# The order of the query tiles in a fused attention and cache compression stage

**Trace summary.** One profiled execution on the slowest core, in us unless ns is written; L12 is line 12 of the kernel. 1 busy time (PEld: TensorE's weight loads), 2 busy tenths in 40 slices (PEclk: granted clock), 3 DMA queues, 4 the chain that ended last, 5 costly groups with the idle time before them and its releaser, 6 DMA issues. The chain is left out here.

```text
span 2258.5 us, 35786 instructions
## 1 busy us (share of the span) xinstructions
PE 2017.6 (89%) x13417; PEld 1873.9 (83%) x13417; DVE 987.7 (44%) x2164; ACT 661.8 (29%) x1419; POOL 49.7 (2%) x89
## 2 busy tenths in 40 slices
PE   3987989886799999999776999999999999999885
PEld 3976868665688888888655999999999999999885
DVE  6223743215355555554556453332233322335545
ACT  4211511220334444443443333320122101213442
POOL 2000000000000000000000000000000000000000
PEclk9988999897799999999997999999999999999998
DMA  3110022224211112211336111111111111111112
GB/s 117 37 38 1 0 66 65 79 87 136 97 44 39 38 43 76 70 29 39 104 104 221 47 38 47 46 47 43 41 46 46 46 47 47 46 35 42 54 36 85
DMA packets 117380, 133.91 MB, mean 59 GB/s; under 512 B 16313, under 2 KB 97234, under 8 KB 116186
## 3 DMA queue, kind: packets, MB, share of 16 engines
q1 hardware_dynamic: 107866, 124.69, 17.6%
q10 hardware_dynamic: 9408, 7.88, 1.1%
HBM read 121.18 MB, written 15.53 MB: 61 GB/s over the span
## 5 line engine op out<-in xcount | busy, mean ns | idle before, releaser
L321 PE MATMUL banks<-normed_high,dense_high 128*128 128x344 f32 x1248 | 401.0, 321 | 13.6 <-DVE ple_result L2326 11.2
L322 PE MATMUL banks<-normed_low,dense_high 128*128 128x344 f32 x1248 | 398.8, 320 | 0.0
L323 PE MATMUL banks<-normed_high,dense_low 128*128 128x344 f32 x1248 | 398.7, 319 | 0.0
L321 PEld LDWEIGHTS banks<-normed_high,dense_high 128*128 128x128 f32 x1248 | 234.7, 188 | 16.7 <-DVE ple_result L2326 13.2
L321 PE MATMUL banks<-xn_high,dense_high 128*128 128x344 f32 x720 | 234.4, 326 | 11.1 <-DVEq L307 11.1
L303 ACT ACTIVATE dense_high<-dense_raw 128x1024 fp32r<-128x1024 f32 (+2 forms) x91 | 89.2, 981 | 527.6 <-PE banks L323 497.4
L322 PEld LDWEIGHTS banks<-normed_low,dense_high 128*128 128x128 f32 x1248 | 234.5, 188 | 0.3 <-issue 0.2
L323 PEld LDWEIGHTS banks<-normed_high,dense_low 128*128 128x128 f32 x1248 | 234.7, 188 | 0.0
L322 PE MATMUL banks<-xn_low,dense_high 128*128 128x344 f32 x720 | 233.0, 324 | 0.0
L323 PE MATMUL banks<-xn_high,dense_low 128*128 128x344 f32 x720 | 232.8, 323 | 0.0
L1279 PE MATMUL banks<-cache_high,compress_w_high 128*128 128x256 f32 x512 | 153.5, 300 | 12.6 <-DVE cache_low L1511 12.6
(11 more groups left out here) (362 smaller groups left out, 3661.8 us busy)
## 6 DMA issues: line engine op xcount, KB each, us to landing
dense_raw<-in_w_gate_up SPq DMA_DIRECT2D x44, 512.0 KB, 3.7
kv_a<-in_cache_cmp SPq DMA_DIRECT2D x256, 64.0 KB, 1.9
key_slot<-in_slc_k SPq DMA_DIRECT2D x128, 64.0 KB, 1.8
dense_raw<-in_w_down SPq DMA_DIRECT2D x16, 512.0 KB, 3.5
value_slot<-in_slc_v SPq DMA_DIRECT2D x80, 64.0 KB, 1.8
x_chunk<-in_x SPq DMA_DIRECT2D x8, 516.0 KB, 3.7
h<-in_x SPq DMA_DIRECT2D x1, 4128.0 KB, 13.9
out_y<-result SPq DMA_DIRECT2D x8, 516.0 KB, 3.0
```

The source lines that it names most:

```text
L321: self.nc.tensor.matmul(out, self.high[:, s, k], high[:, k, cols(g)], start=k == 0, stop=False)
L322: self.nc.tensor.matmul(out, self.high[:, s, k], low[:, k, cols(g)], start=False, stop=False)
L323: last = self.nc.tensor.matmul(out, self.low[:, s, k], high[:, k, cols(g)], start=False, stop=k == n - 1)
```

**Old kernel.**

| | us |
|---|---|
| median of 3 runs | 2249.94 (2248.28 to 2250.41) |
| the profiled execution | 2260.24 |
| its span in the trace | 2258.5 |
| PE busy | 2017.6 (89%) |
| DVE busy | 987.7 (44%) |
| ACT busy | 661.8 (29%) |
| units 0 to 47, with compression | about 612 to 1060 |
| units 48 to 63, without | about 1060 to 1172 |

**Reference program.**

```python
SEQ, DEC_BATCH, PAST_LEN, WINDOW = 1024, 8, 2048, 512
N_HEADS_NSA, N_KV_HEADS, HEAD_DIM, GQA_GROUP = 8, 2, 64, 4
CMP_BLOCK, CMP_STRIDE, CMP_HIDDEN, SEL_BLOCK, SEL_TOPK = 32, 16, 256, 64, 16

def compress_kv(kv, pos, w1, w2):
    ...
    h_lo = jnp.einsum('bnschd,csdf->bnchf', halves + posh[0][:, :, None, :], w1h[:, 0])
    h_hi = jnp.einsum('bnschd,csdf->bnchf', halves + posh[1][:, :, None, :], w1h[:, 1])
    hid = jax.nn.silu(h_lo[:, :-1] + h_hi[:, 1:])
    return jnp.einsum('bnchf,cfd->bnchd', hid, w2)

def hybrid_layer(...):
    ...
    kv_blocks = compress_kv(kvc_all, cmp_pos, cmp_w1, cmp_w2)
    o_cmp, p_cmp = compressed_attention(q_a, kv_blocks, qpos)
    top_idx, sel_ok = select_blocks(p_cmp, qpos, kvs_all.shape[1])
    o_slc = selected_attention(q_a, kvs_all, top_idx, sel_ok, qpos)
    o_win = window_attention(q_a, kv_ext, win_kpos, qpos, win_prefix.shape[1])
    o_nsa = (gate_a[:, :, 0] * o_cmp + gate_a[:, :, 1] * o_slc + gate_a[:, :, 2] * o_win)
    ...
```

**Change tried.** Units 0 to 47, which carry the compression, are now tiles 5, 0, 4, 1, 3, 2 of all four groups. Units 48 to 63 are tiles 7 and 6 of the four groups. Nothing else is edited; the work is the same in total.

```diff
+    short = [(g, i) for g in range(GQA) for i in (5, 0, 4, 1, 3, 2)]
     units = []
-    for g in range(GQA):
-        for i in (7, 0, 6, 1, 5, 2, 4, 3):
-            first = max(0, i - WINDOW // P)
-            units.append((g, i, "slc", 0, i + 1))
-            units.append((g, i, "near", first, i + 1 - first))
+    for g, i in short + [(g, i) for g in range(GQA) for i in (7, 6)]:
+        first = max(0, i - WINDOW // P)
+        units.append((g, i, "slc", 0, i + 1))
+        units.append((g, i, "near", first, i + 1 - first))
     return units
```

**Outcome.** The kernel now needs 1.7% more time.

The changed order is slower: 2289.55 us median (2286.8 to 2292.75, four runs) against 2250.18 us, a ratio of 1.0173 with a 95% interval of 1.0152 to 1.0193, or 39 us.

A forecast was written before the change was run, and what follows sets the result against it. TensorE was taken to bound the compressed stretch. Net -29 us there and +40 us in the tail sum to +11, less some 2 or 3 for a slightly better clock: 2258 us, between 2245 and 2269.

The forecast's parts named there:

- Moved work: 34 key tiles move from the compressed stretch to the tail: 35 us less TensorE work there, 35 (38 at clock 0.92) more here.
- The wait for the value bank: In the compressed stretch, idle time at the single value bank grows from 19.0 to 25 us, with 32 short units instead of 24.
- The tail: Last 16 units, without compression: 40 us longer, idle staying at 1.66 us a unit, 27 us against 25.
- The other side: Long units cover most of the tail's chain: idle 8 us, full clock, tail 123 us, thus 2232 us; faster by over 0.2%: 0.17.

**Why the forecast had the direction and missed the size.**

The forecast was 2258 us, at most 2269; the kernel took 2289.55 us, 39 us more than before where 8 had been forecast.

**The main cause.** The work that moved costs about the same in either place. What the change adds is waiting at two places, and both times TensorE waits for something that stands too far back in VectorE's program. Under the compression it is the weighing of the older unit: with the weighing ahead of VectorE's share of the compression, the stretch became 46.0 us shorter in the changed order and 27.5 us in the old one, so the change added 18.5 us there. In the tail it is the copy of the transposed probabilities: with the copy ahead of the weighing, the tail became 19.6 us shorter in the changed order and 9.6 us in the old one, so the change added 10.0 us there. With 3.4 us for the moved work this makes the 31.9 us by which the stage grew. The times say the same, less sharply: the weighing first took 2.09% of before's time off the changed order (ratio to before 1.0173 to 0.9964) and 1.25% off the old one (to 0.9875), a difference of 0.84% or 19 us; the copy first took 1.16% and 0.31% off, again 0.85% or 19 us. With the intervals combined each of these is known to about 10 us, so which of 10 and 19 us is nearer for the tail stays open. The two edits together were not run; in the changed order each left the other stretch as it was (157.1 us of tail, 442.1 us of stretch). The 7 to 8 us of the 39 that lie outside the 31.9 are not located.

**Moved work (forecast: 35 us less in the stretch, 35 to 38 us more in the tail).** About right. With the waits for the bank taken out, the stretch took 426.5 us in the old order and 396.1 in the new, 30.4 us less; with the copy first, the tail took 103.8 and 137.6 us, 33.8 us more, of which 2.8 us are waits.

**The wait for the value bank (forecast: 19 us becomes 25, as 32 short units instead of 24 meet the compression).** This step failed most. The listed waits became 31.4 us, in 36 places instead of 24, and what they really cost, by the stretch with and without them, went from 27.5 to 46.0 us: 18.5 us more where 6 had been forecast. Four things were wrong in it. The count: the 24 waits of the old order were put to its 24 units of tiles 0 to 3, but only 14 of them (some 11 us) are there, the other ten stand before products of tiles 4 to 7; that both numbers are 24 is chance. The cause: units of few key tiles were said not to cover the weighing, which takes 0.8 us. What has to be covered is 3.8 us, from the first head's transposes through ScalarE's copy, its share of the compression, VectorE's splitting, and the weighing behind that. An earlier value product, which should have helped if the weighing alone were late, made the kernel 57 us slower and the listed waits 67.2 us, because it took work out of those 3.8 us. The scaling: TensorE fills them with the work of three neighbouring units, so a short unit waits longer when its neighbours are short too (the near unit of tile 1, in the same third of a compression step, 0.50 us with six key tiles of scores beside it and 0.94 us with four); counting short units missed that. The price: a wait in the list is not all that it costs, as the clock of the stretch was 0.97 with the waits and 0.99 without; how the rest divides is not shown, since the ends of TensorE's instructions are modelled.

**The tail (forecast: 40 us longer, its idle time unchanged, its clock a little better).** It became 43.8 us longer. That long units do not cover the chain was right, but that their idle time stays, at 1.66 us a unit, was the second step that failed: TensorE waited 32.7 us against 25.2, about 2 us a unit, and the clock fell from 0.92 to 0.89 instead of rising. 30.7 us of the waits, against some 13 before, are for VectorE's copy, which VectorE reaches only after two maxima and the weighing. The old tail's 0.92 already spoke against a gain: that stretch idles in nearly every unit, and more such units do not idle less.

**The other side (forecast: long units cover the chain, the clock is full, 2232 us).** It did not happen. Twelve small matmuls added ahead of the transposes in nearly every iteration of the tail did lift the clock to 0.98 and gave 16 us back, but the tail, with them in it, still took 151.5 us where 123 had been put.

**Other explanations.** That it is the mixing of groups: with tiles 7 and 0 in the tail and the groups mixed in the same way the kernel took 2253.95 us, as before. That a group's 12 units now fill whole compression steps, so that a unit meets the same third in every group: they do so in that run too, and its waits for the value bank were 16.7 us, against 19.0 before. That short units belong in the tail instead: with tiles 1 and 0 there the stage was 24.3 us shorter in the trace, but the kernel took 2254.31 us, since the next stage then waited 23.9 us, until SyncE had issued its 160 loads.

What stays open: a second bank for the value products under the compression was not tried. All eight are in use there (four for scores, two for transposes, one for values, one for the compression). The Trainium skill, "PSUM — Partial Sum Buffer", section "PSUM bank collisions raise a hardware error", says that two engines may not be on one bank at the same time, even at different columns, within the same quadrant of 32 partitions. By that, value products in the free columns of a score bank would have to keep clear of the engines that work on its scores; no run here shows such a collision.

**What to carry to other kernels.**

A wait that names a buffer's release is a question about the order of the engine that releases it: follow the timeline back from the release to what stood ahead of it, since here moving one 0.8 us operation forward made the stretch 27.5 us shorter in the old order and 46.0 in the new. Work taken out of a stretch shortens it only as far as that work was not covering a chain; price the move by the chain, and not by the matmuls. Before shortening a stage, look for what else runs in it to the end, here 160 loads at about 0.6 us to issue.

**What the runs showed of the hardware.**

Here the listed waits of TensorE cost more than their length: taking away 31.4 us of them made the stretch with the compression 46.0 us shorter, at a clock of 0.99 instead of 0.97, and in the changed order's tail 8.5 us less of them made it 19.6 us shorter. In the tail the granted clock rose with it from 0.89 to 0.96, and with small matmuls added in the waits it rose to 0.98. A mean of 0.89 is time at either of two levels: seven transposes, after 1.91 us without work, took 1.65 us almost wholly at the low one (1.2 GHz; granted clock 0.53 while they ran), and seven others 0.96 us at the full one (2.4 GHz). The Trainium skill, "TensorE: Matmul & The Clock Gate", section "What's actually happening", puts it as "the default state is throttled, and activity releases the throttle". The run with added matmuls agrees: 0.89 became 0.98.
